# Products of ones in TensorE's waits: norms, first probabilities and routing

## The edit

`hold_clock` multiplies the tile `ones` with itself, 256 float32 columns, into a bank that nobody reads, a fixed number of times, with no wait and no signal. It is called ahead of and behind the sums at the entries of layers 0 and 1 and of the second block, ahead of the first transposes of probabilities in both layers, and ahead of the ranks and the gather of the routing.

```diff
+            def hold_clock(bank, count):
+
+                for _ in range(count):
+                    mm(bank[:, 0:T], ones[:, 0:P], ones[:], start=True, stop=True, skip_group_check=True)
+
...
             def entry_norm(L):
+                hold_clock(main[1], 12)
                 token_sums(psum[6], norm_f, TOKENS, L, 0)
                 spread_inverse(psum[7], inv_col, TOKENS, L, 0)
+                hold_clock(main[1], 9 if L else 22)
...
                     i = {17: 0, 18: 2, 23: 4}[c]
+                    if c == 17:
+                        hold_clock(psum[7], 12)
                     turn_probs(L, i)
                     turn_probs(L, i + 1)
...
+            hold_clock(main[1], 13)
             token_sums(psum[6], norm_f2, TOKENS, DEPTH, 0)
             spread_inverse(psum[7], inv_col2, TOKENS, DEPTH, 0)
+            hold_clock(main[1], 24)
             token_sums(psum[4], norm_f2, TOKENS_2, DEPTH, 1)
             spread_inverse(psum[5], inv_col2, TOKENS_2, DEPTH, 1)
+            hold_clock(main[1], 9)
...
             route_sums(3)
+            hold_clock(psum[3], 14)
             route_ranks()
+            hold_clock(psum[3], 16)
             gather()
```

## What the kernel has to compute

```python
def rms_norm(x, g):
    y = x * lax.rsqrt(jnp.mean(x * x, axis=-1, keepdims=True) + EPS)
    return y * g
# first block, twice
    h = rms_norm(x, norm_mix[l])
    ... = jnp.split(h @ w_in[l], split_at, axis=-1)
    ...
    p = jax.nn.softmax(jnp.where(keep, att, -jnp.inf), axis=-1)
    return jnp.einsum('bqhk,bqkhd->bqhd', p, v_sel)
    ...
    x = x + (jax.nn.gelu(ff_g) * ff_u) @ ffn_down[l]
# after it
x = rms_norm(x, norm_final)
h = jnp.concatenate([meta, x], axis=1)
u = rmsnorm(h, norm_mix[l])
...
# hier_moe
p_group = jax.nn.softmax(t @ wg_r + bg_r, axis=-1)
g_val, g_idx = lax.top_k(p_group, 1)
sel = jnp.take_along_axis(e_logits, g_idx[:, :, None], axis=1)[:, 0]
top_v, top_i = lax.top_k(sel, TOP_K)
...
for e in range(N_EXPERTS):
    out = out + combine[:, e:e + 1] * ((silu(t @ w_gate[e]) * (t @ w_up[e])) @ w_down[e])
```

## Baseline

| | us |
|---|---|
| median of 3 runs | 1675.71 (1675.7 to 1676.49) |
| span of the profiled execution | 1674.3 |
| TensorE busy | 1592.2 (95%) |
| VectorE busy | 1275.6 (76%) |
| ScalarE busy | 944.9 (56%) |

### Profiler output for the unedited kernel

One profiled execution on the slowest core, in us unless ns is written; L12 is line 12 of the kernel. 1 busy time (PEld: TensorE's weight loads), 2 busy tenths in 40 slices (PEclk: granted clock), 3 DMA queues, 4 the chain that ended last, 5 costly groups with the idle time before them and its releaser, 6 DMA issues.

```text
span 1674.3 us, 27882 instructions
## 1 busy us (share of the span) xinstructions
PE 1592.2 (95%) x11532; PEld 1494.8 (89%) x11532; DVE 1275.6 (76%) x1573; ACT 944.9 (56%) x1011; POOL 49.0 (3%) x43
## 2 busy tenths in 40 slices
PE   5999999999998998999999998899999899999997
PEld 5999999999997988999999997798899688888886
DVE  6898685776667798676676666785895789888986
ACT  5647654554445746654554444555543677777674
POOL 0100001000000110001000000000000000000000
PEclk9999999999998999999999999899999899999999
DMA  8555445455555464445555554254344499999993
GB/s 234 149 168 174 135 133 187 148 189 192 175 190 146 144 177 151 151 127 176 166 200 175 190 186 151 76 170 133 101 156 156 154 369 346 359 360 361 362 354 112
DMA packets 223407, 325.91 MB, mean 195 GB/s; under 512 B 21584, under 2 KB 180176, under 8 KB 223312
## 3 DMA queue, kind: packets, MB, share of 16 engines
q1 hardware_dynamic: 223312, 324.55, 58.4%
HBM read 320.20 MB, written 1.05 MB: 192 GB/s over the span
## 4 chain that ended last, share of the span: by engine, by line
PE 77%; DVE 14%; ACT 4%; issue 3%; DMA 0%; POOL 0%; DVEq 0%; ACTq 0%
PE bank L2141 23%; PE bank L2142 23%; PE bank L2143 23%; DVE w_lo L1263 3%; ACT w_hi L748 1%; DVE work L1455 1%; PE bank L2491 1%; DVE w_lo L1725 1%; PE bank L2597 1%; DVE work L1758 1%; DVE work L1399 1%; DVE work L1257 1%; PE bank L2650 0%; DVE work L1473 0%; DVE work L1403 0%
## 5 line engine op out<-in xcount | busy, mean ns | idle before, releaser
L1263 DVE TENSOR_TENSOR w_lo<-w_raw,w_hi 128x2048 fp32r<-128x2048 f32 x158 | 363.7, 2302 | 117.3 <-ACT w_hi L748 116.5
L2141 PE MATMUL bank<-act_h,w_hi 128*128 128x256 f32 (+1 forms) x1408 | 409.4, 291 | 17.8 <-DVE act_l L1305 8.7
L2143 PE MATMUL bank<-act_h,w_lo 128*128 128x256 f32 (+1 forms) x1408 | 401.9, 285 | 0.0
L2142 PE MATMUL bank<-act_l,w_hi 128*128 128x256 f32 (+1 forms) x1408 | 401.8, 285 | 0.0
L748 ACT CAST w_hi<-w_raw 128x2048 fp32r<-128x2048 f32 x158 | 300.5, 1902 | 34.3 <-PE bank L2143 34.3
L2141 PEld LDWEIGHTS bank<-act_h,w_hi 128*128 128x128 f32 x1408 | 270.6, 192 | 23.5 <-issue 11.3
L2142 PEld LDWEIGHTS bank<-act_l,w_hi 128*128 128x128 f32 x1408 | 270.8, 192 | 0.4
L2143 PEld LDWEIGHTS bank<-act_h,w_lo 128*128 128x128 f32 x1408 | 270.7, 192 | 0.0
L2142 PE MATMUL bank<-u_l,w_hi 128*128 128x256 f32 x768 | 217.6, 283 | 0.0
L2143 PE MATMUL bank<-u_h,w_lo 128*128 128x256 f32 x768 | 217.3, 283 | 0.0
L2141 PE MATMUL bank<-u_h,w_hi 128*128 128x256 f32 x768 | 216.2, 281 | 0.0
(11 more groups left out here) (473 smaller groups left out, 2838.2 us busy)
## 6 DMA issues: line engine op xcount, KB each, us to landing
w_raw<-in_w_in SPq DMA_DIRECT2D x88, 1024.0 KB, 5.5
w_raw<-in_ffn_up SPq DMA_DIRECT2D x48, 1024.0 KB, 5.2
w_raw<-in_e_gate SPq DMA_DIRECT2D x25, 1024.0 KB, 7.0
w_raw<-in_ffn_down SPq DMA_DIRECT2D x24, 1024.0 KB, 4.9
w_raw<-in_e_up SPq DMA_DIRECT2D x22, 1024.0 KB, 6.9
w_raw<-in_e_down SPq DMA_DIRECT2D x22, 1024.0 KB, 7.2
w_raw<-in_w_out SPq DMA_DIRECT2D x16, 1024.0 KB, 5.0
w_raw<-in_w_branch SPq DMA_DIRECT2D x12, 1024.0 KB, 5.0
```

What stands on the lines that cost most here:

```text
L1263: V.tensor_tensor(w_lo[c % RING][:], w_raw[c % RING][:], w_hi[c % RING][:].bitcast(F32), ALU.subtract).then_inc(sem[f"lo_ready{c % RING}"], 1)
L2141: mm(out, a_hi, b_hi, start=first, stop=False, skip_group_check=True)
L2142: mm(out, a_hi, b_lo, start=False, stop=False, skip_group_check=True)
L2143: return mm(out, a_lo, b_hi, start=False, stop=last, skip_group_check=True)
```

## A guess before measuring

TensorE, busy 95% of the span and carrying the chain, was taken to set the end. Clock gains against filler overruns, place by place, summed to +1.6 us, giving 1677.3 us, range 1670.5 to 1683.

## On the chip

The edit cost 0.54% of the run time.

The changed kernel takes 1684.73 us (1684.46 to 1684.83, 4 runs) against 1675.7 (1674.41 to 1676.49, 4 runs) for the kernel before: ratio 1.0054, interval 1.0042 to 1.0065. It is slower by 9.0 us, outside the predicted range. The profiled span grew from 1674.3 to 1682.7 us, by 8.4.

A forecast was written before the change was run, and what follows sets the result against it.

The forecast's parts named there:

- the price of a filler: At every filler row: a product of ones is two records and costs 0.43 us, so 12 are 5.1 us.
- most rows overrun: Nearly every filler row overruns its wait, by 1.3 to 4.3 us, and delays the sum, spread or gather behind it.
- Its rival: At every filler row: a filler costs one record, 0.21 us; all fit, some 11 us saved; faster by over 0.2%: 0.18.
- the sum of +1.6 us: Over all places, gain against overrun: the kernel slower by 1.6 us, nearly nothing; within 0.2%: 0.49.
- start: Fillers at the kernel's start: gain against overrun, a net loss of 0.8 us.
- probabilities of layer 0: Fillers ahead of layer 0's first transposes of probabilities: gain against overrun, a net gain of 0.2 us.
- entry of layer 1: Fillers around the sums where layer 1 begins: gain against overrun, a net gain of 0.3 us.
- probabilities of layer 1: Fillers ahead of layer 1's first transposes of probabilities: its 5.1 us wait just holds 12, a net gain of 2.3 us.
- entry of the second block: Fillers around the sums where the second block begins: gain against overrun, a net loss of 2.5 us.
- routing: Fillers ahead of the ranks and gather: overruns +3.5 us, gather at full clock -2.4, a net loss of 1.1 us.
- a way to slower: Clock already low at start and routing: first six fillers of each 0.43 us slower, about 1682 us; slower by over 0.2%: 0.33.

## Review

### Why the prediction was wrong

**The main cause of the slowdown: most rows of fillers are half again as long as the waits they stand in, or longer.** A product of ones with 256 float32 columns is two records and 0.43 us at full clock. TensorE takes instructions in order, so 9 to 24 of them hold up the sums, the spread or the gather by the amount that they overrun: the 24 in the second block took 10.4 us in a wait of 5.9. With every count halved the kernel took 1667.75 us, 17 us less than the changed kernel's 1684.73 and 7.8 less than the 1675.53 of the kernel before, at the changed kernel's mean granted clock of 0.994. With only the second block's three rows halved it took 1679.6, 5.1 us less than the changed kernel.

The Trainium skill, page "FP8 and Floating Point Precision", section "TensorE Precision Notes", says that true FP32 takes four passes through the array. Four passes of 256 columns at 2.4 GHz come to 0.427 us, an estimate worked out from that page's count. The trace agrees: 0.43 us for each filler.

**Right: the price of a filler, and that most rows overrun.** The prediction priced a filler at 0.43 us from two records seen in a norm. Its rival, that a filler costs one record of 0.21 us and all would fit, is refuted by the timeline: 12 fillers are 24 records and took 5.34 us.

**Wrong: the sum of +1.6 us.** The trace shows +8.4. The terms, as forecast and as measured (us):

| term | forecast | measured |
|---|---|---|
| start | +0.8 | +1.9 |
| probabilities of layer 0 | -0.2 | 0.0 |
| entry of layer 1 | -0.3 | +0.9 |
| probabilities of layer 1 | -2.3 | -2.3 |
| entry of the second block | +2.5 | +2.8 |
| routing | +1.1 | +1.6 |
| clock falls at places without fillers | none | +1.6 and +1.2 |
| slower stretch ahead of the routing | none | +0.65 |

Three steps make up most of the miss: clock falls at places without fillers, which the sum put at nothing (+2.8 measured), the entry of layer 1 (1.2 more than forecast) and the start (1.1 more).

- *Entry of layer 1.* The step that failed is that products regained at full clock shorten this stretch. VectorE sets its length: from the end of the spread to the product that waits for VectorE's convolution (L1351) it is 16.69 us before (530.92 to 547.61), 16.70 in the changed kernel (533.74 to 550.44) and 16.71 with half the fillers (528.44 to 545.15), with the clock low, full and partly low at its beginning. Faster products only lengthen the wait at its end, from 0.2 to 1.3 us. What counts is when the spread ends, and the 12 fillers put that off by 0.9 us: from the last product of layer 0 to the spread's end it is 6.16 us before and 7.06 after. The spread and the product behind the wait in the kernel before:

```profile
529.70 1.22 PE L2215 MATMUL bank<-cst,tiny 128*128 128x128 f32 x4 [0.56 <-DVE tiny L1290]
...
547.61 0.36 PE L2141 MATMUL bank<-act_h,w_hi 128*128 128x256 f32 x1 [0.17 <-DVE work L1351]
```

- *Start.* The fillers could not begin at once: TensorE waited until 6.49 us for the constants. The 12 then ran partly at half pace, 8.00 us instead of 5.34 (the profile's clock column reads 1.00 there all the same, so the mean granted clock does not count this), and the sums came at 14.33 instead of 11.82. The prediction had named this as a way to slower, without its late beginning.
- *Routing.* The forecast set overruns of 3.5 us against a gain of 2.4; its own lengths and waits (6.0 us in 3.8, 6.8 in 4.2) give 4.8. In the trace the ranks came 2.1 us later and the gather another 2.3, of which faster products gave back 0.6 and 2.2.
- *Clock falls elsewhere.* The prediction had no term for them. In the profiled execution of the kernel before, a wait of 2.1 us ahead of layer 1's last index scores cost no clock; in that of the changed kernel the same wait was followed by 0.50 at 616 us. With 4 more fillers in that wait there was no fall, 1.4 us were won there, and the clock fell in the routing, where 14 fillers then took 9.05 us for 6.29; the kernel took 1684.92, no less. With fillers ahead of the probabilities alone, the 2.25 us won in layer 1 were given back mainly behind the slot tables, at a clock of 0.50; the kernel took 1676.28 against 1675.53. That the fillers cause or move these falls is not shown. Up to the first probabilities, at 148 us, that last kernel runs the instructions of the kernel before, and still the clock fell at 86 us in the kernel before (first row) and not in the other (second row; columns: PE, PEld, DVE, ACT, POOL, granted clock, DMA, GB/s):

```profile
86.00:88.00 2.00, 2.00 (x11) 2.00 (x10) 1.97 (x2) 1.55 (x3) 0.83 (x1) 0.50 1.05 295
86.00:88.00 2.00, 2.00 (x19) 2.00 (x19) 1.97 (x3) 0.91 (x2) 0.43 (x1) 1.00 1.04 250
```

So whether the +1.6 and +1.2 belong to the change or to the execution stays open.

The Trainium skill, page "TensorE: Matmul & The Clock Gate", section "What's actually happening", says that the default state is throttled and activity releases the throttle, and that the same kernel measures different numbers of slow products from run to run. The traces agree with the first: the falls to 0.50 came behind a wait or behind products of few columns or transposes, as at 616 us behind a wait of 2.1 us and at 1344 us behind 20 products of 4 columns and 10 transposes. That the clock at 86 us was 0.50 in one trace and 1.00 in another, behind the same instructions, fits the second; no run here shows that the spread of the kernel before, 1673.58 to 1677.87 us over 19 runs, comes from it.

The 0.65 us ahead of the routing (36 records in 4 us instead of 38 at 1262 to 1282 us, at a granted clock of 1.00) are not explained. They are not the fillers' length: the kernel with every count halved and the one with the probabilities' fillers alone lost 0.6 us there too, the other two nothing.

### What to carry to other kernels

Size a filler by the spacing of its records in the trace, and count the records of one product: two for the plain float32 tile of ones here, one (0.12 us) for the kernel's own products of rounded parts, which are kept as float32r. Leave slack, as a filler that overruns delays the very instruction that the engine waits for, and every engine behind it; too few cost less here than too many, 1667.75 against 1684.73 us. Then ask, stretch by stretch, whether TensorE sets the pace behind the wait: where another engine does, a regained clock buys only a longer wait at its end.

### What was not expected of the hardware

The granted clock fell although TensorE was shown as busy all the time: behind the routing's products of mostly 1 to 20 columns it was 0.50 at 1304 to 1308 us, 100% busy, in the kernel with four more fillers, and 1.00 at the same place of the changed kernel, behind the same products. And half as many fillers, which left waits of 0.3 to 2.7 us, gave the same mean granted clock, 0.994, as fillers that filled every wait they stood in.
